# Late key tiles asked for first, and two products of a sample batch in another order

## The chip, the cores and the metric

The kernel runs on one core of one Trainium2 chip. The time is device microseconds of one launch; the median of several launches counts, and lower is better.

## The reference

Two trunk layers of a hybrid decoder, for a prompt of 512 rows and for 8 sample sequences ("batches" below) of 8 new rows each, every one with a past of 2048 rows:

```python
def _mixers_sample(h, pool_cmp, pool_sel, buf_win, buf_dil, page_table, ...):
    q_a, kv_c, kv_s, kv_w, gate, q_b, kv_b = _project(h, w_in)
    kvc = _compress(concatenate([gather(pool_cmp), kv_c]), pe, w1, w2)     # MLP over chunks of 32 raw rows
    blocks = _sel_blocks(concatenate([gather(pool_sel), kv_s]))
    o_cmp, o_sel = _nsa_global(q_a, pos, kvc, blocks, slopes_a)           # compressed, and top 16 blocks
    o_win = _window_sample(q_a, win_all, n_win, slopes_a)                 # last 512 rows
    o_dil = _dilated_sample(q_b, dil_all, n_dil, slopes_b)                # (128,1), (512,4), (2048,16)
    y = _merge(o_cmp, o_sel, o_win, gate, o_dil, w_out)
```

`_nsa_global` sums the compressed branch's probabilities over the heads of a group into an importance per block of 64 rows and chooses the 16 best blocks. `_dilated_sample` attends over three classes of keys, at distances 1, 4 and 16. `gather` reads 16 pages of 128 rows through a page table. Prompt attention, an output projection and a squared-ReLU MLP complete a layer.

## The kernel before

Each layer has four stages: projections, prompt attention, the 8 sample batches one after another, then output projection and MLP. The engines' programs are written out by hand, each with its own order; counting semaphores tie them together (`name.at(it, k)` is the k-th event of batch `it`; its `ev` and `load_sem` are events of engines and of transfers). The sample batches are a hardware loop of 7 on every engine, with the eighth written behind it.

*TensorE in a batch* (`batch(it, more)`): the dilated scores of one tile and of class 1 (L1242; then the event kda_used), of four more tiles, the new rows' scores (L1259); the compressed keys and values (L1266, L1272); scores against compressed, window and new keys (L1279 to L1284); the importance product (L1290), which needs the group sums that VectorE scales from the compressed probabilities; the late dilated class, four key tiles again on line L1242, which completes bank TD_SD; the transposed compressed probabilities (L1296); selected scores (L1302); transposes of window and dilated probabilities (L1312, L1320); the dilated value products (L1334, L1336) and window ones (L1343); transposes of the selected probabilities (L1353 to L1357). Then come the first products of the compression of the *next* batch (`compress(0, 0, 3)`, L1223), which wait until all 16 raw tiles of that batch have landed; the selected values (L1369, L1373, event oa_full); the rest of the compression (L1223) with the output in its midst (L1381, L1386).

*SyncE in a batch* asks for all tiles on one queue, in this order: it reads the 16 page numbers of the next batch into registers (`page_numbers`, L484), waits for the compression to be done with the old raw tiles (h_full), asks for raw tiles 0 and 1 (`load_raw`, L487, 128 KB each), waits for kda_used and asks for the 4 late key tiles (`load_dilated_k_rest`, L510, 1024 KB, over tiles of class 1), asks for raw tiles 2 to 8, waits for TD_SD and asks for the next batch's first nine key tiles (`load_dilated_k`, L505 and L506, 2304 KB), raw tiles 9 to 15, then the window and value tiles (L502, L513), and after oa_full the 16 selected tiles (L487).

*VectorE in a batch*: copies and negated scores of the compressed and window branches, the scaled group sums (L1833), the new rows' scores; then the block choice from the importance product (L1842 to L1851: sums, two rounds of the 8 largest, a mask, event s_mask); then the dilated scores from TD_SD with their least value (L1813 and L1807, L1809, L1858); then the copies of the transposed probabilities (L1860, L1863 to L1868), which TensorE's transposes and value products wait for. GpSimd turns the mask into a bias (L883), which VectorE needs for the selected scores. ScalarE computes the exponentials (L733).

Of the kernel before, what the change touches and what calls it, by code (L numbers as in the profile page):

```python
# [22 lines left out]
ALU = mybir.AluOpType  # L23
ACT = mybir.ActivationFunctionType
X = mybir.AxisListType.X
# [56 lines left out]
TD_SD, TD_PTC, TD_PTW, TD_PTD, TD_PTS, TD_N = 0, 1, 2, 3, 4, 6  # L82
# [6 lines left out]
ND_TILES, ND_A = 13, 5  # L89
# [98 lines left out]
def build(nc, i, o):  # L188
    ctx = ExitStack()
    with ctx:  # L190
        def sb(name, *shape, dt=F32):
            return ctx.enter_context(nc.sbuf_tensor(name, list(shape), dt))

        def load_sem(name, per):
            return Count(ctx, nc, name, per, 16)

        def ev(name, per):
            return Count(ctx, nc, name, per)


        const = {n: sb("c_" + n, *a.shape) for n, a in constants().items() if n in FIRST}
# [25 lines left out]
        stat = sb("stat", P, 64)  # L227
        sm = sb("sm", P, 64)
# [7 lines left out]
        def part(at, *shape, rows=slice(0, P)):  # L236
            n = int(np.prod(shape))
            v = zone[rows, at:at + n]
            if len(shape) == 1:
                return v  # L240
            names = "abcd"[:len(shape)]
            return v.rearrange(f"p ({' '.join(names)}) -> p {' '.join(names)}",
                               **dict(zip(names[1:], shape[1:])))
# [36 lines left out]
        s_d = part(m + 2048, 448)  # L280
# [21 lines left out]
        bank = [ctx.enter_context(nc.psum_tensor(f"bank{n}", [P, 512], F32)) for n in range(8)]  # L302
# [24 lines left out]
        for n in range(NZ):  # L327
# [22 lines left out]
        kda_ld, kdb_ld = load_sem("dilated_ka_loaded", 2), load_sem("dilated_kb_loaded", 1)  # L350
        vd_ld = load_sem("dilated_v_loaded", 1)
        td_full, td_used = ev("bank01_full", TD_N), ev("bank01_used", TD_N - 1)
# [30 lines left out]
        waits_taken_sp, waits_taken_act, waits_taken_pool, waits_taken_pe, waits_taken_dve = (  # L383
            ctx.enter_context(nc.semaphore(f"waits_taken_{e}")) for e in ("sp", "act", "pool", "pe", "dve"))
# [32 lines left out]
        def _(sp):  # L417
# [10 lines left out]
            with sp.Fori(0, DEPTH) as l:  # L428
# [54 lines left out]
                def page_numbers(b):  # L483
                    return [sp.value_load(pages[0:1, ds(b * NPG + g, 1)], min_val=0, max_val=POOL - 1) for g in range(NPG)]  # L484

                def page_rows(page, g, cache, dst, sem):
                    sp.dma_start(dst[:, g, :], i[cache][L, ds(page, 1)].rearrange("o q p f -> (o q p) f")).then_inc(  # L487
                        sem.sem, 16)

                def of_batch(name, b):  # L490
                    return i[name][L, ds(b, 1)].rearrange("o q p g f -> (o q p) g f")

                def load_raw(page, groups):
                    for g in groups:
                        page_rows(page[g], g, "cache_kv_cmp", raw.rearrange("p (g f) -> p g f", g=NPG), raw_ld)
# [8 lines left out]
                def load_dilated_k(b):  # L504
                    sp.dma_start(kda, of_batch("dilated_k", b)[:, 0:ND_A, :]).then_inc(kda_ld.sem, 16)  # L505
                    sp.dma_start(kdb, of_batch("dilated_k", b)[:, ND_A:ND_A + 4, :]).then_inc(kdb_ld.sem, 16)  # L506

                def load_dilated_k_rest(b):
                    sp.wait_ge(kda_used.sem, kda_used.at(l * NB + b, 1))
                    sp.dma_start(kda[:, 0:4, :], of_batch("dilated_k", b)[:, ND_A + 4:, :]).then_inc(kda_ld.sem, 16)  # L510
# [8 lines left out]
                page = page_numbers(0)  # L519
# [12 lines left out]
                load_dilated_v(0)  # L532
                with sp.Fori(0, NB - 1) as b:
                    it = l * NB + b
                    page = page_numbers(b + 1)
                    sp.wait_ge(h_full.sem, h_full.at(it, 2))
                    sp.sem_inc(waits_taken_sp, 1)
                    load_raw(page, range(0, 2))
                    load_dilated_k_rest(b)
                    load_raw(page, range(2, 9))  # L540
                    sp.wait_ge(td_full.sem, td_full.at(it, TD_SD + 1))
                    load_dilated_k(b + 1)
                    load_raw(page, range(9, NPG))
                    sp.wait_ge(win_pv.sem, win_pv.at(it, 1))
                    sp.wait_ge(od_full.sem, od_full.at(it, 1))
                    load_window(b + 1)
                    load_dilated_v(b + 1)
                    sp.wait_ge(oa_full.sem, oa_full.at(it, 1))
                    sp.sem_inc(waits_taken_sp, 1)
                    load_selected(page)  # L550
# [363 lines left out]
        def _(pe):  # L914
# [3 lines left out]
            def rows_transposes():  # L918

                for t in range(NT):  # L920
                    R = ROWS[t]
                    pe.wait_ge(x_ld[t].sem, x_ld[t].at(0, 1))
                    for half in range(2):
                        if t >= 2:
                            pe.wait_ge(x_put.sem, x_put.at(0, 2 * (t - 2) + half + 1))
                            pe.sem_inc(waits_taken_pe, 1)
                        B = bank[2 * (t % 2) + half]
                        for j in range(4):
                            k = half * 4 + j
                            last = tr(B[:, j * P:j * P + R], x_rows[0:R, t, k * P:(k + 1) * P], ident[0:R, 0:R])  # L930
                        last.then_inc(x_tr.sem, 1)

            def norm_sums(r, odd, B):

                ones, S = const["all_ones"][:], B[:, 400:400 + NT]
                pe.wait_ge(sq_add.sem, sq_add.at(r, 3))
# [35 lines left out]
            def unit_operands(u):  # L972

                kind, c, j = UNITS[u]
                B = hT if kind == "out" else xT if kind == "up" else uT[c % 2]
                T = t_d if kind == "up" or kind == "down" and c == 3 else t_h
                return (lambda h, k: B[:, 4 * h + k, 0:HALF], lambda k: B[:, 4 + k, HALF:TOK], lambda q, k: T[:, q, k, :])

# [204 lines left out]
            with pe.Fori(0, DEPTH) as l:  # L1183
# [44 lines left out]
                def batch(it, more):  # L1228
# [17 lines left out]
                    def dilated_class(first):  # L1246

                        for p in range(4):
                            for g in range(4):
                                last = dilated_scores(first + g, p)  # L1250
                        return last
# [19 lines left out]
                    for k in range(2):  # L1271
# [12 lines left out]
                    mm(B[low, 64:128], q_a, kns[:], start=True, stop=True, skip_group_check=True).then_inc(  # L1284
                        sc_full.sem, 1)

                    B = bank[SC_BANK[SC_IMP]]
                    pe.wait_ge(s_gs.sem, s_gs.at(it, 1))
                    pe.sem_inc(waits_taken_pe, 1)
                    mm(B[:, 0:P], gs[:], s_c, start=True, stop=True).then_inc(sc_full.sem, 1)  # L1290

                    pe.wait_ge(kda_ld.sem, kda_ld.at(it, 2))
                    dilated_class(ND_A + 4).then_inc(td_full.sem, 1)
                    pe.wait_ge(td_used.sem, td_used.at(it, max(TD_PTC - 1, 0)))
                    pe.sem_inc(waits_taken_pe, 1)
                    tr(bank[TD_PTC % 2][:, 0:64], s_c, ident[0:64, 0:64]).then_inc(td_full.sem, 1)  # L1296
# [99 lines left out]
                with pe.Fori(0, NB - 1) as b:  # L1396
                    batch(l * NB + b, True)
# [26 lines left out]
        def _(dve):  # L1424
            begin(dve, "vector")
            V = nc.vector
# [299 lines left out]
            with dve.Fori(0, DEPTH) as l:  # L1726
# [73 lines left out]
                def batch(b):  # L1800

                    it = l * NB + b
                    order = Order(ch_s, it)
                    new, put = ds(b * 64, 64), ds(b * NS + SEQ, NS)
                    def new_scores(dst, src, bias, least):

                        V.scalar_tensor_tensor(dst, src, -1.0, bias, ALU.mult, ALU.add).then_inc(order.sem, 1)  # L1807
                        dve.wait_ge(order.sem, order.next())
                        return V.tensor_reduce(least, dst, X, ALU.min)  # L1809

                    def negated(dst, src, bias, least):

                        return V.tensor_tensor_reduce(dst, src, bias, -1.0, BIG, ALU.add, ALU.min, least)  # L1813

                    def small(n):
                        dve.wait_ge(sc_full.sem, sc_full.at(it, n + 1))
                        dve.sem_inc(waits_taken_dve, 1)
                        return bank[SC_BANK[n]]

                    def step(last):  # L1820
                        last.then_inc(order.sem, 1)
                        dve.wait_ge(order.sem, order.next())
                        dve.sem_inc(waits_taken_dve, 1)
# [13 lines left out]
                               sm[high, 23:24]).then_inc(sc_used.sem, 1)  # L1837
                    dve.wait_ge(sc_used.sem, sc_used.at(it, SC_NEW + 1))
                    V.tensor_reduce(stat[high, 24:25], sm[high, 22:24], X, ALU.min).then_inc(s_max.sem, 1)
                    imp = small(SC_IMP)[:, 0:P].rearrange("p (j c) -> p j c", c=4)  # L1840
                    sc_a, sc_b, sc_c, top = topk[:, 0:33], topk[:, 33:66], topk[:, 66:99], topk[:, 99:107]
                    step(V.tensor_reduce(sc_a[:, 0:32], imp, X, ALU.add))  # L1842
# [8 lines left out]
                    V.tensor_scalar(stat[high, 32:48], sc_b[high, 16:32], NEG / 2, NEG, ALU.is_gt, ALU.mult).then_inc(  # L1851
                        s_mask.sem, 1)

                    dve.wait_ge(td_full.sem, td_full.at(it, TD_SD + 1))
                    dve.sem_inc(waits_taken_dve, 1)
                    negated(s_d[:, 0:384], bank[TD_SD % 2][:, 0:384], const["b_dil"][:], sm[:, 24:25])
                    step(new_scores(s_d[:, 384:448], bank[TD_SD % 2][:, 384:448], const["nb_newd"][:, new], sm[:, 25:26]))
                    V.tensor_reduce(stat[:, 26:27], sm[:, 24:26], X, ALU.min).then_inc(td_used.sem, 1)  # L1858
                    dve.wait_ge(td_full.sem, td_full.at(it, TD_PTC + 1))
                    V.tensor_copy(ptc, bank[TD_PTC % 2][:, 0:64]).then_inc(td_used.sem, 1)  # L1860
                    dve.wait_ge(td_full.sem, td_full.at(it, TD_PTW + 1))
# [174 lines left out]
```

## Time and profile before

| | |
|---|---|
| median of 3 runs | 2606.39 us (2605.32 to 2615.37) |
| the profiled execution | 2605.86 us, span 2604.0 us |
| mean granted TensorE clock | 0.964 |
| TensorE busy | 2439.6 us, 94% |
| VectorE, ScalarE, GpSimd busy | 39%, 23%, 19% |
| first sample batch of layer 0 and of layer 1 starts | 457.67 and 1736.26 us from the span's start |
| last one | 768.07 and 2048.20 |

Times in rows are us from the start of the span. PE is TensorE and DVE is VectorE; SPq is SyncE's instruction queue, so a stretch of it in a chain is time that its own instructions took, reads and asks alike. A matmul of float32 appears as two instructions in the counts.

### The profile page before, as it was taken

The numbers are of one execution on the slowest core, as the hardware profiler recorded it, in microseconds if no ns is written. First come the engines' busy times: TensorE is split into PE (matmuls) and PEld (weight loads), VectorE is DVE, ScalarE is ACT, GpSimd is POOL, SyncE is SP. The second block draws the span as 40 slices with busy tenths as digits, with TensorE's granted clock in tenths as the row PEclk, the third lists the DMA queues.
The fourth block names the chain that finished last, engine by engine and source line by source line (L and its number), as shares of the span: only waits on it lengthen the run. The fifth ranks groups of instructions, "written<-read, shape, count | busy, mean of one in ns | idle before, by whom it ended". The sixth has DMA issues, their size and how long they took to land.

```text
span 2604.0 us, 44719 instructions
## 1 busy us (share of the span) xinstructions
PE 2439.6 (94%) x13806; PEld 1755.9 (67%) x13806; DVE 1023.8 (39%) x3087; ACT 598.9 (23%) x1498; POOL 504.4 (19%) x511
## 2 busy tenths in 40 slices
PE   7998999898989999999999989998898989999998
PEld 4545767676666777777745457677666667777776
DVE  2002776434345322335510147753434442323374
ACT  2101564111112332221111025530111123222202
POOL 0001010000004344434200011000000233433340
PEclk9997999898999999999999989999898999999999
DMA  9622001776775354544365310047676743544541
GB/s 329 232 104 91 1 0 66 259 286 229 289 268 204 133 201 167 198 178 152 150 242 177 134 51 1 0 174 271 227 285 231 283 178 151 199 178 159 202 167 37
DMA packets 126229, 448.23 MB, mean 172 GB/s; under 512 B 17665, under 2 KB 89218, under 8 KB 104962
## 3 DMA queue, kind: packets, MB, share of 16 engines
q1 hardware_dynamic: 118768, 433.23, 45.2%
q10 hardware_dynamic: 7314, 13.20, 1.4%
q8 instruction: 72, 1.18, 0.2%
q14 instruction: 75, 0.61, 0.1%
HBM read 435.76 MB, written 152.57 MB: 226 GB/s over the span
## 4 chain that ended last, share of the span: by engine, by line
PE 77%; SPq 7%; issue 6%; DVE 5%; DMA 3%; ACT 1%; DVEq 0%; ACTq 0%; POOLq 0%
PE bank L963 35%; PE bank L1046 15%; PE bank L1126 5%; SPq L487 4%; SPq L484 4%; PE bank L1154 3%; DMA zone<-in_dilated_k 3%; PE bank L1223 3%; PE bank L1334 2%; PE bank L1139 2%; PE bank L1302 1%; PE bank L1242 1%; PE bank L1369 1%; PE bank L1149 1%; PE bank L944 1%
## 5 line engine op out<-in xcount | busy, mean ns | idle before, releaser
L963 PE MATMUL bank<-zone,ring 128*128 128x288 f32 x1664 | 424.8, 407 | 8.0 <-DVE zone L1512 5.4
L1046 PE MATMUL bank<-ring,hT 128*128 128x512 f32 (+3 forms) x960 | 395.5, 566 | 6.8 <-ACTq L701 5.0
L963 PEld LDWEIGHTS bank<-zone,ring 128*128 128x128 f32 x1664 | 314.8, 190 | 101.0 <-DVE zone L1512 10.9
L963 PE MATMUL bank<-zone,w 128*128 128x288 f32 x1408 | 353.5, 406 | 0.0
L963 PEld LDWEIGHTS bank<-zone,w 128*128 128x128 f32 x1408 | 267.5, 190 | 73.9
L1046 PEld LDWEIGHTS bank<-ring,hT 128*128 128x128 f32 (+1 forms) x960 | 169.4, 181 | 200.6 <-issue 186.4
L1223 PE MATMUL bank<-ring,w 128*128 128x128 f32 x2048 | 239.6, 277 | 0.0
L1223 PEld LDWEIGHTS bank<-ring,w 128*128 128x128 f32 x2048 | 232.1, 192 | 2.4 <-issue 2.4
L812 POOL TENSOR_TENSOR w<-ring 128x512 f32<-128x512 f32 x72 | 97.2, 1350 | 552.0 <-PE bank L963 311.0
L680 ACT ACTIVATE zone<-zone,stat 128x32 f32<-128x32 f32 (+4 forms) x256 | 128.4, 502 | 165.2 <-DVE stat L1658 163.3
L617 ACT COPY zone<-bank 128x288 f32<-128x288 f32 x72 | 28.7, 399 | 562.8 <-PE bank L963 534.7
L1126 PE MATMUL bank<-zone 128*128 128x512 f32 (+3 forms) x384 | 150.0, 474 | 0.2
L1154 PE MATMUL bank<-zone 128*128 128x128 f32 (+1 forms) x960 | 141.8, 279 | 0.4
L963 PE MATMUL bank<-xT,ring 128*128 128x288 f32 x512 | 135.3, 407 | 1.9 <-ACT zone L617 1.9
L883 POOL TENSOR_TENSOR zone<-constants,stat 128x1024 f32<-128x1024 f32 x16 | 30.3, 1896 | 513.2 <-DVE stat L1851 513.2
L1154 PEld LDWEIGHTS bank<-zone 128*128 128x128 f32 x960 | 123.1, 193 | 8.5 <-issue 7.0
L1242 PE MATMUL bank<-zone 128*32 128x128 f32 (+1 forms) x1664 | 77.9, 319 | 47.4 <-DMA zone<-in_dilated_k 47.4
L1658 DVE CUSTOM_DVE_ANT_0 zone<-bank,zone 128x32 f32<-128x32 f32 (+4 forms) x256 | 106.5, 416 | 36.6 <-PE bank L1126 22.8
L963 PEld LDWEIGHTS bank<-xT,ring 128*128 128x128 f32 x512 | 97.1, 191 | 29.6 <-ACT zone L617 2.9
L733 ACT ACTIVATE zone<-zone,stat 64x128 f32<-64x128 f32 (+1 forms) x64 | 48.6, 760 | 286.1 <-DVEq L1882 83.8
L815 POOL TENSOR_TENSOR w<-w,ring 128x512 f32<-128x512 f32 x72 | 109.7, 1523 | 13.5 <-POOL w L812 13.5
L609 ACT ACTIVATE ring<-ring,gains 128x256 f32<-128x256 f32 x256 | 105.3, 495 | 0.0
(240 smaller groups left out, 2926.9 us busy)
## 6 DMA issues: line engine op xcount, KB each, us to landing
out_dil_s<-in_state_kv_dil SPq DMA_DIRECT2D x48, 2720.0 KB, 11.9
ring<-in_w_units SPq DMA_DIRECT2D x72, 1024.0 KB, 4.8
zone<-in_dilated_v SPq DMA_DIRECT2D x16, 3328.0 KB, 11.2
ring<-in_cache_kv_cmp SPq DMA_DIRECT2D x256, 128.0 KB, 4.4
ring<-in_cache_kv_sel SPq DMA_DIRECT2D x256, 128.0 KB, 5.8
zone<-in_dilated_k SPq DMA_DIRECT2D x32, 1024.0 KB, 7.4
ring<-in_w_in SPq DMA_DIRECT2D x10, 2048.0 KB, 8.0
zone<-in_dilated_k SPq DMA_DIRECT2D x16, 1280.0 KB, 5.5
```

Of the source, the lines that this page charges most:

```text
L484: return [sp.value_load(pages[0:1, ds(b * NPG + g, 1)], min_val=0, max_val=POOL - 1) for g in range(NPG)]
L487: sp.dma_start(dst[:, g, :], i[cache][L, ds(page, 1)].rearrange("o q p f -> (o q p) f")).then_inc(sem.sem, 16)
L609: last = nc.scalar.activation(w_[:, h, k], w_[:, h, k], ACT.Copy, scale=gain_of(l * 2 + 1, 4 * h + k))
L680: nc.scalar.activation(p_sb[:, m % 4, 0:w], p_sb[:, m % 4, 0:w], ACT.Exp, scale=-1.0, bias=stat[:, 16 + m % 4:17 + m % 4], accum_out=stat[ ...
L815: nc.gpsimd.tensor_tensor(c_[:, 1], c_[:, 0], w_[:, 0], ALU.subtract).then_inc(s_comb.sem, 1)
L963: last = mm(dst[:, 0:HALF], lhs[:, k, :], rhs(k), start=first and k == 0, stop=(k == 3), skip_group_check=True)
L1046: last = mm(dst, hT[:, k, t * P:t * P + ROWS[t]], ring[:, n % 2, k * CH:k * CH + width], start=start and k == 0, stop=stop and k == KT - 1)
L1126: mm(bank[m % 2][:, 0:w], q[:, m % 4 * P:(m % 4 + 1) * P], kT[:, 0:w], start=True, stop=True).then_inc(a_s.sem, 1)
L1154: last = mm(dst, p_pt[:, m % 2, c * P:(c + 1) * P], v, start=(c == 0), stop=(c == w // P - 1))
L1223: last = mm(out[:, k, first:first + P], w1[:, s, j, :], rawt[:, :, s, k, j % 8, :], start=(j == 0 and k == 0), stop=(j == 15 and k == 1), ...
L1242: return mm(S[32 * g:32 * g + M, e * P:(e + 1) * P], strips[:, a, at:at + M], tile[:, p * P:(p + 1) * P], start=(j == 0 and p == 0), stop= ...
L1658: V.tensor_tensor_reduce(p_sb[:, m % 4, 0:w], bank[m % 2][:, 0:w], bias, -1.0, BIG, ALU.add, ALU.min, stat[:, 16 + m % 4:17 + m % 4]).then ...
```

## The change

Three moves, nothing added and nothing removed. SyncE waits for kda_used and asks for the late key tiles before it reads the page numbers, and then asks for raw tiles 0 to 8 in one go. TensorE takes the late dilated class ahead of the importance product. VectorE takes the dilated scores ahead of the block choice.

```diff
@@ SyncE, in the loop over batches @@
                     it = l * NB + b
+                    load_dilated_k_rest(b)
                     page = page_numbers(b + 1)
                     sp.wait_ge(h_full.sem, h_full.at(it, 2))
                     sp.sem_inc(waits_taken_sp, 1)
-                    load_raw(page, range(0, 2))
-                    load_dilated_k_rest(b)
-                    load_raw(page, range(2, 9))
+                    load_raw(page, range(0, 9))
                     sp.wait_ge(td_full.sem, td_full.at(it, TD_SD + 1))
                     load_dilated_k(b + 1)
                     load_raw(page, range(9, NPG))
@@ TensorE @@
+                    pe.wait_ge(kda_ld.sem, kda_ld.at(it, 2))
+                    dilated_class(ND_A + 4).then_inc(td_full.sem, 1)
                     B = bank[SC_BANK[SC_IMP]]
                     pe.wait_ge(s_gs.sem, s_gs.at(it, 1))
                     pe.sem_inc(waits_taken_pe, 1)
                     mm(B[:, 0:P], gs[:], s_c, start=True, stop=True).then_inc(sc_full.sem, 1)
 
-                    pe.wait_ge(kda_ld.sem, kda_ld.at(it, 2))
-                    dilated_class(ND_A + 4).then_inc(td_full.sem, 1)
@@ VectorE @@
                     V.tensor_reduce(stat[high, 24:25], sm[high, 22:24], X, ALU.min).then_inc(s_max.sem, 1)
+                    dve.wait_ge(td_full.sem, td_full.at(it, TD_SD + 1))
+                    dve.sem_inc(waits_taken_dve, 1)
+                    negated(s_d[:, 0:384], bank[TD_SD % 2][:, 0:384], const["b_dil"][:], sm[:, 24:25])
+                    step(new_scores(s_d[:, 384:448], bank[TD_SD % 2][:, 384:448], const["nb_newd"][:, new], sm[:, 25:26]))
+                    V.tensor_reduce(stat[:, 26:27], sm[:, 24:26], X, ALU.min).then_inc(td_used.sem, 1)
                     imp = small(SC_IMP)[:, 0:P].rearrange("p (j c) -> p j c", c=4)
...
                         s_mask.sem, 1)
 
-                    dve.wait_ge(td_full.sem, td_full.at(it, TD_SD + 1))
-                    dve.sem_inc(waits_taken_dve, 1)
-                    negated(s_d[:, 0:384], bank[TD_SD % 2][:, 0:384], const["b_dil"][:], sm[:, 24:25])
-                    step(new_scores(s_d[:, 384:448], bank[TD_SD % 2][:, 384:448], const["nb_newd"][:, new], sm[:, 25:26]))
-                    V.tensor_reduce(stat[:, 26:27], sm[:, 24:26], X, ALU.min).then_inc(td_used.sem, 1)
                     dve.wait_ge(td_full.sem, td_full.at(it, TD_PTC + 1))
```

## Rows read from the trace of the kernel before

**Rows 1.** The page's chain that ended last, share of the span by engine

```profile
PE 77%; SPq 7%; issue 6%; DVE 5%; DMA 3%; ACT 1%; DVEq 0%; ACTq 0%; POOLq 0%
```

**Rows 2.** The list of waits: who waited for whom, total us, times, longest

```profile
PE bank L1242 <- DMA zone<-in_dilated_k: 47.4, 14, 5.1
```

**Rows 3.** The chain in order of time, third batch of layer 0: start, us, what

```profile
540.40 0.27 SPq L484
...
552.30 5.71 DMA zone<-in_dilated_k
```

**Rows 4.** TensorE's timeline, third batch and the fourth's start: start, us, instructions

```profile
546.29 2.94 PE L1242 MATMUL bank<-zone 128*128 128x128 f32 x72
...
552.07 0.28 PE L1283 MATMUL bank<-knw,q_s 128*64 128x64 f32 x2
...
558.06 1.93 PE L1242 MATMUL bank<-zone 128*32 128x128 f32 x32 [3.72 <-DMA zone<-in_dilated_k]
...
564.48 2.11 PE L1334 MATMUL bank<-zone 128*128 128x512 f32 x10 [0.84 <-DVE zone L1868]
...
572.35 0.38 PE L1357 MATMUL bank<-stat,constants 128*128 128x1 f32 x2
572.59 1.58 PE L1223 MATMUL bank<-ring,w 128*128 128x128 f32 x12
...
590.76 2.94 PE L1242 MATMUL bank<-zone 128*128 128x128 f32 x72
```

**Rows 5.** SyncE's timeline, third batch: its asks for transfers

```profile
551.08 0.91 SPq L487 DMA_DIRECT2D ring<-in_cache_kv_cmp  x2
...
560.24 0.33 SPq L505 DMA_DIRECT2D zone<-in_dilated_k  x1
...
561.33 3.71 SPq L487 DMA_DIRECT2D ring<-in_cache_kv_cmp  x7
```

**Rows 6.** Transfers, 564.5 to 564.9: KB, median us to landing

```profile
ring<-in_cache_kv_cmp SPq DMA_DIRECT2D x1, 128.0 KB, 6.1
```

**Rows 7.** The same, 1485 to 1496: 16 raw tiles with nothing ahead

```profile
ring<-in_cache_kv_cmp SPq DMA_DIRECT2D x16, 128.0 KB, 2.2
```

**Rows 8.** TensorE's timeline: first and last batch of each layer

```profile
457.67 2.94 PE L1242 MATMUL bank<-zone 128*128 128x128 f32 x72
...
768.07 2.94 PE L1242 MATMUL bank<-zone 128*128 128x128 f32 x72
...
1736.26 2.94 PE L1242 MATMUL bank<-zone 128*128 128x128 f32 x72
...
2048.20 2.94 PE L1242 MATMUL bank<-zone 128*128 128x128 f32 x72
```

**Rows 9.** SyncE's timeline, last batch of layer 0

```profile
770.34 0.33 SPq L510 DMA_DIRECT2D zone<-in_dilated_k  x1
```

**Rows 10.** VectorE's timeline, third batch: block choice, then dilated scores

```profile
555.11 0.29 DVE L1842 TENSOR_REDUCE topk<-bank 128x32 f32<-128x128 f32 x1
...
557.78 0.17 DVE L1851 TENSOR_SCALAR stat<-topk 64x16 f32<-64x16 f32 x1
560.21 0.56 DVE L1813 CUSTOM_DVE_ANT_0 zone<-bank,constants 128x384 f32<-128x384 f32 x1 [2.26 <-PE bank L1242]
...
561.32 0.15 DVE L1858 TENSOR_REDUCE stat<-sm 128x1 f32<-128x2 f32 x1
```

**Rows 11.** Windows: PE, PEld, DVE, ACT, POOL busy, granted clock, DMA share, GB/s

```profile
471.00:472.00 1.00, 1.00 (x6) 0.06 (x2) 0.07 (x1) 0.69 (x2) 0.67 (x1) 0.50 0.85 348
...
561.00:562.00 1.00, 1.00 (x6) 0.31 (x4) 0.51 (x3) 0.50 (x1) 0.00 (x0) 0.92 1.03 184
```

**Rows 12.** TensorE's timeline, first batch: the late class

```profile
466.90 1.94 PE L1242 MATMUL bank<-zone 128*32 128x128 f32 x32 [1.18 <-DMA zone<-in_dilated_k]
```

**Rows 13.** L1302, first batch (0.50), then third: ns min/median/max, first to last

```profile
L1302 PE MATMUL bank<-ring,q_s x8: 964/1061/1113, 469.1 to 471.7; 128*64 128x512 f32 x8
...
L1302 PE MATMUL bank<-ring,q_s x8: 592/604/1097, 560.2 to 562.0; 128*64 128x512 f32 x8
```

## The prediction

> **What bounds the kernel now.** I read the page's chain first: TensorE holds 77% of it, and SyncE's queue (SPq) 7%, which is odd for a queue that only asks for tiles [rows 1]. The list of waits then says where TensorE stands still for data: 14 times for the late key tiles, 47.4 us in all [rows 2]. Both belong to the sample batches, 8 in each layer, so I took one of them apart, the third of layer 0. I count from S, the moment its first dilated product starts (546.29).
>
> The chain of that batch runs through SyncE, not through TensorE: SyncE reads 16 page numbers from S-5.9 (540.40) on [rows 3], asks for the first raw tile at S+4.8 (551.08) [rows 5], 10.7 us after the first read, and for the late key tiles at S+6.0 (552.30), which land 5.7 us later [rows 3]. TensorE had finished the small products before that, all but the importance product, at about S+6.1, and starts the late class at S+11.8 (558.06). It reaches its next raw-dependent product (L1223, three steps of the next batch's compression) at S+26.3 (572.59), and the next batch starts at 590.76, 18.17 us after that [rows 4]. So a batch is 26.3 + 18.17 = 44.5 us. Over all, the 7 intervals of layer 0 take 768.07 - 457.67 = 310.40 us and those of layer 1 take 311.94, together 622.3, mean 44.45 [rows 8].
>
> Layer norms, prompt attention and the MLP are untouched by the diff. All of the change is in these 14 intervals and the two last batches.
>
> **The change part by part.** *Late key tiles first.* SyncE now waits for kda_used before it reads any page number. In a last batch of a layer, where nothing stands between SyncE and that wait already, the ask goes out at 770.34, S+2.27 [rows 9]. With the 5.7 us of [rows 3] the tiles land at S+8.0 in place of S+11.8. That is 3.8 us, and it is the intended gain.
>
> *What is moved behind it.* The 16 page reads no longer lie in the time before S, when SyncE has nothing else to do. They start when the ask has been issued: S+2.27 plus 0.33 for the instruction plus about 0.2. Then 10.7 us [rows 3, 5] to the first raw tile: S+13.5, where it was S+4.8. Nine raw tiles follow. Seven take 3.71 us and two 0.91, with 0.33 of it the last one's own, so the pitch is 0.56 to 0.58 [rows 5]; nine take 4.9, and a wait that is long satisfied 0.2. So the next batch's key tiles are asked for at S+18.65, where they were asked for at S+13.95 (560.24) [rows 5]. The order behind them is unchanged: two key transfers, seven raw tiles. Today the last of these seven is asked for at 561.33 + 6 x 0.56 = 564.7 and lands 6.1 us later, at 570.8 [rows 5, 6], which is 10.6 us after the first key transfer was asked for. Moved as a block, the last raw tile lands at S+18.65 + 10.6 = S+29.25.
>
> Is 10.6 us right? A raw tile alone lands in 2.2 us [rows 7], so 4 of the 6.1 us are queueing behind 2.3 MB of keys. That queue comes along with the block. The nine tiles ahead are 128 KB at a pitch of 0.57, slower than the engines can take, so they leave at most a microsecond of backlog: S+29.0 to S+30.2. The Trainium skill (DMA: Bandwidth & Descriptors, "Queues, rings and completion order") says that an engine consumes the descriptors of a ring in order; by it the raw tiles cannot overtake the keys, and the trace agrees as far as 6.1 against 2.2 us shows it.
>
> *Who waits.* TensorE's L1223 needs all 16 raw tiles of the next batch. Today they are there 1.8 us before it (570.8 against 572.59) [rows 4, 6]. That slack is smaller than the 4.7 us by which the asks move. And TensorE now comes early.
>
> *TensorE and VectorE between.* The late class starts at S+8.0 and takes 1.93, so its bank is full at S+9.9, ahead of the importance product. VectorE's dilated scores take 1.26 us (560.21 to 561.47) and its block choice 2.84 (555.11 to 557.95) [rows 10]. Today the choice lies in TensorE's wait and costs nothing. With the new order it comes after the scores: 10.1 + 1.26 + 2.84 = S+14.2. The copies of the transposed probabilities stand behind it on VectorE, and TensorE's value products (L1334) behind these. They cannot start before S+14.2, and have no reason to start after today's S+18.2 (564.48) [rows 4]; with two transposes and copies behind the choice I take S+15.9. So TensorE is ready for L1223 between S+22.3 and S+26.3, likely S+24.0. Either way the raw tiles at S+29.25 come last, and both reorderings (importance product, block choice) cost and gain nothing in these 14 intervals: the wait for raw tiles covers them. If that cover were gone, they would decide between 22.3 and 26.3. In the two last batches no raw tile is waited for; there the choice behind the scores costs perhaps 0.4 us each, taken as 1 us in all.
>
> *The sum without the clock.* A batch becomes 29.35 + 18.17 = 47.5 us. 14 x 47.5 = 665, against 622.3: +43 us, and 1 for the last batches: +44. With S+29.0 to S+30.2 it is +39 to +56.
>
> *The clock.* TensorE would stand still for about 5.3 us ahead of the compression. Today it stands still ahead of the late class; the granted clock is then at its lower level (0.50, 1.2 of 2.4 GHz) and comes back in the slice 561 to 562, so 3 us after the work resumed at 558.06 [rows 4, 11]. In the first batch it resumed at 466.90 [rows 12] and was still at 0.50 in the slice 471 to 472 [rows 11], some 5.4 us. The late class shows little of that, for its products are small; the selected-score products (L1302) do: median 1061 ns at the lower level, 604 at the higher [rows 13], a factor of 1.76. After the change the low stretch falls on compression products and the selected values, which stand back to back. Of 3.0 to 5.4 us at the lower level 43% is lost: 1.3 to 2.3 us a batch, 1.6 taken. 14 x 1.6 = 22. The lower bound is nothing, if the clock does not fall there or comes back at once. The Trainium skill (TensorE: Matmul & The Clock Gate, "Wait — 56ns, not 53.3ns?") has products of 128 columns at 106.7 ns cold and 55.6 warm, start to start; by it an estimated 48% of the stretch would be lost, 1.4 to 2.6 us a batch.
>
> In all +66 us. The profiled execution took 2605.86 and the median of the three runs is 2606.39, so it makes no difference which I add to: 2672 us, 2.5% slower.
>
> SyncE itself does not become later still: the ask for the selected tiles waits for the selected output (some 4 to 5 us after L1223), takes 8 us and is over some 4 us before the next S; its own next ask waits for kda_used at S+1.9.
>
> **The rivals.** *Slower, but the clock costs nothing* (the mechanism above alone): 2606 + 44 = 2650. For it: compression products also wait for their weights, so they may be less bound by the clock than L1302 is. Against it: L1302 lost 43% of its speed [rows 13].
>
> *Slower still*: each resumption costs the full 2.3 us, or the raw backlog is the whole microsecond and more: 14 x (30.3 + 18.17 + 2.3) = 711, +89 and more, 2695 to 2715.
>
> *Faster, the raw tiles hidden.* If the page reads are quick once SyncE is out of the other waits, or the raw tiles land before TensorE asks, a batch is 24.0 + 18.17 = 42.2: 14 x 42.2 = 590, -32, so 2574. It decides in favour of the change from the point where the last raw tile lands before S+26.3, that is 2.95 us earlier than I have it; the full gain needs 5.3, half of the page reading. Against it: the reads are one chain of SyncE instructions, 10.7 us [rows 3, 5], with nothing in them that waits for another engine.
>
> *The raw tiles do not queue behind the keys.* The last is asked for at 18.65 + 1.1 + 3.4 = S+23.1 and lands 2.2 us later as in [rows 7]: S+25.3, a batch of 43.6, 14 x 43.6 = 610, -12: 2595. Against it: 6.1 us in [rows 6].
>
> *No change*: the last raw tile at S+26 to S+26.8 by some mixture, 2606 give or take 10.
>
> **How the numbers follow.** A change below 0.5% (13 us) can hardly be told from none. Chances: forecast (2655 to 2695) 0.62; no clock cost (2640 to 2655) 0.20; slower still (over 2695) 0.09; tiles not queued 0.04; raw tiles hidden 0.03; no change 0.02. That is slower 0.91, same 0.02, faster 0.07. The range leaves out the last three, and a little above: 2640 to 2702.
>
> **What would show it.** In the profile after: SyncE's L510 at S+2.3 in every batch and page reads behind it; the wait of TensorE for in_dilated_k down from 3.4 to about 2 us a batch; a new wait of TensorE at L1223 for in_cache_kv_cmp of about 5 us, 14 times, some 70 us in all; batches of 47.5 to 49.5 us; the low clock at that wait and after it. The chain should go from kda_used through SyncE's reads (L484) and the raw tiles to L1223. The last batches should differ by less than a microsecond. I am wrong if L1223 finds its tiles there: then either the reads took far less than 10 us or the tiles overtook the keys. I am wrong in the size if the clock stays high through the wait (2650) or stays low through the compression (2700).

## The result, and the profile after

| | before | after |
|---|---|---|
| runs | 4: 2605.32 to 2623.88 us, median 2610.88 | 4: 2689.37 to 2701.53 us, median 2694.14 |
| profiled execution, its span | 2605.86, 2604.0 us | 2701.53, 2699.7 us |
| mean granted clock | 0.964 | 0.953 |

The ratio is 1.031, interval 1.027 to 1.036: slower by some 83 us. The forecast was 2672 (ratio 1.025), the range 2640 to 2702.

The chain of the changed kernel by engine, against [rows 1]: TensorE's share has fallen from 77 to 64%, SyncE's and the transfers' have risen by 2 and 1 points. The shares listed add up to 99% there and to 87% here, so this view is only a first hint.

```profile
PE 64%; SPq 9%; issue 5%; DMA 4%; DVE 4%; ACT 1%; DVEq 0%; ACTq 0%; POOLq 0%
```

In its list of waits the one for late key tiles, 47.4 us in [rows 2], is smaller, and a larger one has appeared in front of the compression (L1222, which was L1223). Nearly every line number of the changed kernel is one lower.

```profile
PE bank L1222 <- DMA ring<-in_cache_kv_cmp: 75.3, 14, 7.0
...
PE bank L1241 <- DMA zone<-in_dilated_k: 27.3, 16, 4.1
```

TensorE's timeline, third batch of layer 0 as in [rows 4]; S is now 567.06:

```profile
567.06 2.94 PE L1241 MATMUL bank<-zone 128*128 128x128 f32 x72
...
574.22 1.08 PE L1241 MATMUL bank<-zone 128*32 128x128 f32 x32 [1.10 <-DMA zone<-in_dilated_k]
...
581.92 3.34 PE L1333 MATMUL bank<-zone 128*128 128x512 f32 x10 [0.84 <-DVE zone L1867]
...
591.26 0.38 PE L1356 MATMUL bank<-stat,constants 128*128 128x1 f32 x2
596.75 2.93 PE L1222 MATMUL bank<-ring,w 128*128 128x128 f32 x12 [5.10 <-DMA ring<-in_cache_kv_cmp]
...
616.26 2.94 PE L1241 MATMUL bank<-zone 128*128 128x128 f32 x72
```

The late class starts at S+7.2 (it was 11.8), TensorE is ready for the compression at S+24.6 (it was 26.4), and gets its raw tiles at S+29.7. SyncE's timeline of the same batch, against [rows 5, 9]:

```profile
569.39 0.33 SPq L510 DMA_DIRECT2D zone<-in_dilated_k  x1
580.54 4.87 SPq L487 DMA_DIRECT2D ring<-in_cache_kv_cmp  x9
585.75 0.33 SPq L505 DMA_DIRECT2D zone<-in_dilated_k  x1
586.26 0.33 SPq L506 DMA_DIRECT2D zone<-in_dilated_k  x1
586.83 3.87 SPq L487 DMA_DIRECT2D ring<-in_cache_kv_cmp  x7
```

The ask for the late tiles is out at S+2.3. Then nothing is asked for during 11 us while SyncE reads page numbers; the first raw tile goes at S+13.5, the key tiles at S+18.7. The last raw tile's row, asked for at 586.83 + 3.87 - 0.33 = 590.37, answers to [rows 6]:

```profile
ring<-in_cache_kv_cmp SPq DMA_DIRECT2D x1, 128.0 KB, 6.3
```

It lands at 596.67, and L1222 starts at 596.75. The chain of the changed kernel in order of time shows the same path, from the ask for the late tiles through the page reads (L484) to the compression:

```profile
569.39 0.33 SPq L510
569.78 0.07 SPq L484
...
579.92 0.15 SPq L484
580.33 0.10 SPq L487
...
590.37 6.34 DMA ring<-in_cache_kv_cmp
596.75 2.93 PE bank L1222 x12
```

The batches, from the start of the first to that of the last, take 352.13 us in layer 0 (464.70 to 816.83) and 354.24 in layer 1 (1789.54 to 2143.78): 706.4 against 622.3 [rows 8], +84.0 of the 95.7 us between the two profiled spans. Another 7.0 us lie ahead of the first batch of layer 0, where the programs are the same, and 4.5 between the last batch of layer 0 and the first of layer 1. Neither can be put down to the change: over the fourteen traces of this document the first batch starts anywhere from 450.9 to 464.7, and the stretch between the layers' batches takes 965.4 to 977.5 us. What follows the last batch is equal (555.8 and 555.9).

### The profile page after: what moved, and what is told of

Same layout as the page of the kernel before. It is cut to its first block, busy times and chain, and to the rows that moved or that the text cites. A ratio compares the mean times of both kernels' runs of the same rounds, so it can differ in the third digit from the quotient of the medians.

```text
span 2699.7 us, 44719 instructions
## 1 busy us (share of the span) xinstructions
PE 2481.4 (92%) x13806; PEld 1786.1 (66%) x13806; DVE 1025.2 (38%) x3087; ACT 599.5 (22%) x1498; POOL 503.8 (19%) x511
## 4 chain that ended last, share of the span: by engine, by line
PE 64%; SPq 9%; issue 5%; DMA 4%; DVE 4%; ACT 1%; DVEq 0%; ACTq 0%; POOLq 0%
PE bank L962 33%; PE bank L1222 9%; PE bank L1045 7%; SPq L484 4%; SPq L487 4%; DMA ring<-in_cache_kv_cmp 3%; PE bank L1125 3%; PE bank L1153 2%; PE bank L1368 2%; PE bank L1138 1%; PE bank L1241 1%; PE bank L1148 1%; PE bank L943 1%; PE bank L1380 0%; DVE zone L1657 0%
## 5 line engine op out<-in xcount | busy, mean ns | idle before, releaser
L962 PEld LDWEIGHTS bank<-zone,ring 128*128 128x128 f32 x1664 | 314.8, 190 | 101.0 <-DVE zone L1511 10.8
L1222 PE MATMUL bank<-ring,w 128*128 128x128 f32 x2048 | 258.4, 289 | 75.3 <-DMA ring<-in_cache_kv_cmp 75.3
L1222 PEld LDWEIGHTS bank<-ring,w 128*128 128x128 f32 x2048 | 249.1, 203 | 78.9 <-DMA ring<-in_cache_kv_cmp 76.5
L814 POOL TENSOR_TENSOR w<-w,ring 128x512 f32<-128x512 f32 x72 | 109.6, 1522 | 13.5 <-POOL w L811 13.5
L818 POOL TENSOR_TENSOR w<-ring,w 128x512 f32<-128x512 f32 x72 | 100.0, 1389 | 12.8 <-POOL ring L815 10.7
```

The source lines that it names most:

```text
L814: nc.gpsimd.tensor_tensor(c_[:, 1], c_[:, 0], w_[:, 0], ALU.subtract).then_inc(s_comb.sem, 1)
L818: nc.gpsimd.tensor_tensor(c_[:, 2], w_[:, 1], c_[:, 1], ALU.subtract).then_inc(s_comb.sem, 1)
L962: last = mm(dst[:, 0:HALF], lhs[:, k, :], rhs(k), start=first and k == 0, stop=(k == 3), skip_group_check=True)
L1222: last = mm(out[:, k, first:first + P], w1[:, s, j, :], rawt[:, :, s, k, j % 8, :], start=(j == 0 and k == 0), stop=(j == 15 and k == 1), ...
```

## The experiments

Each ran on one chip with the kernel before and is given as a ratio to it, with its 95% interval. The numbers of batches are read off TensorE's timeline; "ready" is the end of the last product ahead of the compression, counted from the batch's start.

**SyncE as before, both reorderings kept** (e1). The diff takes back the move on SyncE:

```diff
-                    load_dilated_k_rest(b)
                     page = page_numbers(b + 1)
                     sp.wait_ge(h_full.sem, h_full.at(it, 2))
                     sp.sem_inc(waits_taken_sp, 1)
-                    load_raw(page, range(0, 9))
+                    load_raw(page, range(0, 2))
+                    load_dilated_k_rest(b)
+                    load_raw(page, range(2, 9))
```

> SyncE's order is that of the kernel before; TensorE's and VectorE's new orders are kept. Theory A (the page reads behind kda_used are the cause, the two reorderings only ride along): the late key tiles land at S+11.8 as before, no wait for raw tiles at the compression. The reordering is no longer covered: in the changed kernel TensorE is ready for the compression 14.7 to 16.3 us after the late class ended, against 12.7 before, so a batch is 2 to 3.5 us longer, 14 of them: +28 to +50 us, about 2640. Theory B (the reorderings cost nothing): within 5 us of the kernel before. Theory C (the reorderings carry the loss): over 2680.

Measured: 1.0099 (1.0065 to 1.0134), median 2637.89. In 10 of the 14 batches with a successor the late class starts at S+11.2 to 11.9 and TensorE is ready at S+27.7 to 28.5; none waits at the compression. The absolute number of theory A is met (about 2640), the cost that it gives is not: the kernel before took 2617.37 on this chip, and the 14 intervals take 644.8 us against 622.3, so 1.6 us a batch where A had 2 to 3.5. B and C fall: without their cover the reorderings cost 1%, and they don't carry the change's 3%.

**SyncE's move alone** (e2): the same lines the other way, in the kernel before.

> Only SyncE's new order; TensorE and VectorE as before. Theory A: the wait for raw tiles covers what the reorderings cost, so this is as slow as the changed kernel: the first compression product at S+30 in every batch, +75 to +90 us over the kernel before, about 2690. Theory C (the reorderings carry a share of the loss): 2665 or less.

Measured: 1.0336 (1.0284 to 1.0389), median 2697.24. The compression starts at S+29.6 to S+31.1 in every batch. Its list of waits:

```profile
PE bank L1222 <- DMA ring<-in_cache_kv_cmp: 68.1, 14, 6.8
...
PE bank L1241 <- DMA zone<-in_dilated_k: 3.9, 3, 1.8
```

So SyncE's move makes all of the loss by itself. The 68.1 us here and 75.3 in the changed kernel differ because TensorE came to the wait later here (ready at S+23.6 to 26.3, in the changed kernel 23.2 to 26.6), not because the tiles came sooner.

**Each reordering alone**, SyncE as before (e10, e11): the diffs are the change's TensorE part alone and its VectorE part alone.

> The kernel before with TensorE's move alone (late class ahead of the importance product), SyncE and VectorE as before. Theory A: the importance product now also waits for the late key tiles (S+11.8), so VectorE does the block choice after them and the dilated scores after that; TensorE is ready at about S+29 instead of S+26.3: 14 x 2.7 = +38 us, 2640 to 2655, more than both moves together cost (+1.0%). Rival: as before, within 5 us.

> The kernel before with VectorE's move alone (dilated scores ahead of the block choice), SyncE and TensorE as before. Theory A: the choice waits behind the scores for the late tiles as it does with both moves, so the cost is that of both, +1.0%, about 2637 on a kernel before of 2610. Rival: the cost of both moves comes from TensorE's alone, and this one is within 5 us of the kernel before.

Measured: TensorE's move alone 1.0258 (1.0228 to 1.0287), VectorE's alone 1.0090 (1.0054 to 1.0127). The second is as expected. The first costs more than the 2640 to 2655 I gave: 2679.9. Its fourth batch (S = 602.55), TensorE's and VectorE's timelines and windows of it:

```profile
614.03 1.93 PE L1242 MATMUL bank<-zone 128*32 128x128 f32 x32 [5.42 <-DMA zone<-in_dilated_k]
...
623.40 3.91 PE L1334 MATMUL bank<-zone 128*128 128x512 f32 x10 [0.84 <-DVE zone L1868]
```

```profile
616.84 0.29 DVE L1842 TENSOR_REDUCE topk<-bank 128x32 f32<-128x128 f32 x1 [5.53 <-PE bank L1292]
...
619.72 0.56 DVE L1813 CUSTOM_DVE_ANT_0 zone<-bank,constants 128x384 f32<-128x384 f32 x1
```

```profile
625.00:627.00 2.00, 2.00 (x9) 0.15 (x8) 0.53 (x4) 0.00 (x0) 0.00 (x0) 0.50 0.57 190
```

VectorE stands idle 5.5 us for an importance product that now queues behind the late tiles, then does choice and scores in a row, and the value products start at S+20.9, which is where a readiness at S+29 puts them. What the expectation left out is that TensorE's clock is then at its lower level: the ten value products take 3.91 us instead of 2.11 [rows 4]. Put together the two moves cost 1.0%, less than TensorE's alone. VectorE then does the scores while it waits for the importance product, and the value products start at S+19.7 on average in place of S+20.9. That is 1.2 of the 3.1 us a batch between the two runs; the other 1.9 come after the start of the value products, which take 2.11 us in most batches of e1, at the higher level.

**Twelve of the sixteen page numbers read ahead of the wait** (e3 in the changed kernel, e4 in the kernel before):

```diff
...
+                    page = page_numbers(b + 1, range(0, 12))
                     load_dilated_k_rest(b)
-                    page = page_numbers(b + 1)
+                    page = page + page_numbers(b + 1, range(12, NPG))
                     sp.wait_ge(h_full.sem, h_full.at(it, 2))
                     sp.sem_inc(waits_taken_sp, 1)
                     load_raw(page, range(0, 9))
```

> The changed kernel, but SyncE reads 12 of the 16 page numbers before it waits for kda_used and the other 4 after the ask for the late key tiles. Theory A: the raw asks come 12 x 0.64 = 7.7 us earlier, the last raw tile lands at S+22, before TensorE is ready (S+23.2 to S+24.6, as in the changed kernel). No wait for raw tiles, batches of 41.4 to 42.8 us, 14 of them 580 to 599 against 622: 2568 to 2587. Theory D (the raw tiles are late because the transfers are slow, not because they are asked for late): a wait of 3 us and more stays, over 2640.

> SyncE as in the run with split reads, TensorE and VectorE in the order of the kernel before. Theory A with the reorderings as a cost of their own: TensorE is ready at S+23.4 as in the last batches of the kernel before, where the late tiles were there in time; batches of 41.6 us, 582 in all, -40: about 2567, and up to 15 us faster than with the new orders. Theory E (taking the late class first is worth its place once nothing else is late): slower than with the new orders by 3 us or more.

Measured: 0.9884 (0.9845 to 0.9923), median 2585.72, with the new orders; 0.9928 (0.9898 to 0.9959), median 2596.08, with the old. SyncE's timeline of e3, fourth batch (S = 589.07):

```profile
591.42 0.34 SPq L510 DMA_DIRECT2D zone<-in_dilated_k  x1
594.75 4.86 SPq L487 DMA_DIRECT2D ring<-in_cache_kv_cmp  x9
599.95 0.33 SPq L505 DMA_DIRECT2D zone<-in_dilated_k  x1
```

Late tiles at S+2.35 *and* raw tiles at S+5.7, where the changed kernel had 13.5. The wait for raw tiles is gone (0.4 us, once). That settles the cause: same transfers, same sizes, same order; only the time at which twelve reads are made differs, and 3.1% slower becomes 1.2% faster.

e4 missed its number: batches of 41.6 to 41.9 us are there (three of them), but most take 44.3, and its 14 intervals take 609.7 us against 598.3 in e3. By the letter that is theory E, but e7 and e9 below, where the clock stays up, speak against a worth of the order by itself. Two batches of that one run, TensorE's timeline, S = 543.52 and S = 1904.33:

```profile
552.71 3.41 PE L1302 MATMUL bank<-ring,q_s 128*64 128x512 f32 x8
...
556.61 0.49 PE L1312 MATMUL bank<-c_ident,zone 64*128 64x64 f32 x5 [0.49 <-DVE stat L1858]
...
558.88 2.11 PE L1334 MATMUL bank<-zone 128*128 128x512 f32 x10 [0.84 <-DVE zone L1868]
```

```profile
1913.52 1.94 PE L1302 MATMUL bank<-ring,q_s 128*64 128x512 f32 x8
...
1917.43 0.49 PE L1312 MATMUL bank<-c_ident,zone 64*128 64x64 f32 x5 [1.97 <-DVE stat L1858]
1918.21 1.00 PE L1320 MATMUL bank<-c_ident,zone 128*128 128x128 f32 x4 [0.29 <-ACT zone L733]
1920.05 3.91 PE L1334 MATMUL bank<-zone 128*128 128x512 f32 x10 [0.84 <-DVE zone L1868]
```

```profile
554.00:555.00 1.00, 1.00 (x4) 0.24 (x2) 0.62 (x4) 0.00 (x0) 0.00 (x0) 0.50 0.89 228
...
1920.00:1922.00 2.00, 1.95 (x2) 0.50 (x2) 1.50 (x7) 0.00 (x0) 0.00 (x0) 0.50 0.98 413
```

In the second batch the granted clock is at its lower level (0.50 in the window) while the value products run. The same code was 2.7 us longer. No transfer is late there; the clock is what is left. The first batch has a low stretch as well, but earlier, over the selected scores (3.41 us in place of 1.94). There it costs nothing, for TensorE then waits for VectorE less (0.49 in place of 1.97 us). What a low stretch costs depends on the work that it falls on.

**Is it the clock?** In the changed kernel TensorE gets 24 products that nobody reads, ahead of its wait for raw tiles (e6):

```diff
                     if more:
+                        for _ in range(24):
+                            mm(bank[HID_BANK[0]][:, 0:P], w1[:, 0, 0, :], ident[:], start=True, stop=True,
+                               skip_group_check=True)
                         pe.wait_ge(raw_ld.sem, raw_ld.at(it + 1, NPG))
```

> The changed kernel with 24 products of 128x128 that nobody reads, placed on TensorE ahead of its wait for the raw tiles (5.4 us of work where it stands idle 5.4 us); the results are overwritten. Theory H (the clock falls because TensorE stands idle, and the compression then runs at the lower level): the granted clock stays at 1.0 there, the rest of the batch takes 18.2 instead of 20.5 us, the first compression product stays at S+30: 14 x 2.3 = 32 us faster than the changed kernel, about 2662. Theory I (the low stretch has another cause or the compression is bound by its weights): no gain, or a loss of up to 10 us where the fill outlasts the wait.

Measured: 1.0222 (1.0182 to 1.0261), median 2671.82, where the changed kernel has 1.0314 (1.0265 to 1.0363). Its TensorE timeline and windows, third batch (S = 556.21):

```profile
580.66 5.60 PE L1360 MATMUL bank<-c_ident,w 128*128 128x128 f32 x48
586.10 1.57 PE L1222 MATMUL bank<-ring,w 128*128 128x128 f32 x12
```

```profile
586.00:588.00 2.00, 2.00 (x23) 1.88 (x23) 0.00 (x0) 0.00 (x0) 0.00 (x0) 1.00 1.10 469
```

The last raw tile of this batch, asked for at 579.66, lands 6.3 us later, at S+29.8, and the compression starts at S+29.9, when the unread products end. The clock stays at 1.00, the first twelve instructions take 1.57 instead of 2.93 us, and the rest of the batch 18.2 instead of 20.5 in 13 of the 14 batches (19.8 in the other). Theory H, and 24 wasted products a batch pay: from the first batch's start to the last one's the two layers take 680.8 us instead of 706.4. That is 25.6 of the 32 us expected: the compression starts 0.4 us later than in the changed kernel on average (30.35 against 29.97), and in one batch, where the tiles came 2.65 us after the unread products had ended, the granted clock fell to 0.50 again, which is the 19.8. The two ratios' intervals only just stand apart; the batches are the firmer reading.

**The value tiles behind the raw tiles** (e5):

```diff
                     load_window(b + 1)
+                    sp.wait_ge(raw_ld.sem, raw_ld.at(it + 1, NPG))
                     load_dilated_v(b + 1)
```

> The changed kernel, but SyncE asks for the next batch's value tiles (3328 KB) only when all its raw tiles have landed. In the changed kernel the last raw tile landed 11.6 us after the first key transfer was asked for, not the 10.6 of the kernel before, and there the value tiles were asked for before the raw tiles had landed. Theory F (the value tiles share the engines with the raw tiles ahead of them): the first compression product moves from S+30.0 to S+29.3 to 29.5, 14 x 0.5 to 0.7 = 7 to 10 us faster than the changed kernel, about 2685. Theory G (transfers behind don't matter; the longer time is the backlog of the nine raw tiles ahead): the product stays at S+30, same time.

Measured: 1.0341 (1.0302 to 1.0380); the compression still starts at S+29.6 to S+30.2, but for one batch. Theory G: 3.3 MB asked for behind the raw tiles do not delay them by more than 0.2 us (from the ask for the keys to the compression 11.0 us on average, in the changed kernel 11.2; the 11.6 in the expectation is near the longest of its batches). That the backlog of the nine tiles ahead makes the rest of the difference is left over by this, and was not tried by itself.

**The gaps filled** (e7, e8, e9): unread products, on a free bank, in TensorE's gaps, on top of the split reads.

```diff
+                    def fill(n):
+                        for _ in range(n):
+                            mm(bank[7][:, 0:P], const["both_halves"][:], ident[:], start=True, stop=True, skip_group_check=True)
...
+                    fill(6)
                     pe.wait_ge(s_gs.sem, s_gs.at(it, 1))
```

> The kernel with split page reads and the old orders, with 6, 7 and 3 unread products in TensorE's three gaps of a batch (before the importance product, before the window transposes, before the value products). In the run without them most batches had a low stretch from S+14 to S+21 and were ready at S+26.2, the others at S+23.5. Theory H: no low stretch, ready at S+23.5 in every batch, 16 x 2.2 = 35 us at most and 25 likely faster than without: about 2572 against a kernel before of 2610. Theory I: the same as without, 2596, or slower.

> The kernel with split page reads and the new orders, with 5, 4, 4 and 3 unread products in TensorE's four gaps (before the late class, before the window transposes, before the dilated transposes, before the value products). Theory H: ready at S+23.3 in every batch, 16 x 1.2 = about 19 us faster than without: 2565 to 2570. Theory I: the same as without, 2586, or slower. If the order matters by itself, this run and the one with the old orders differ by more than 5 us.

> The filled kernel with the new orders, with the second group of 4 unread products moved: from behind the selected scores to between their two halves, where TensorE's gap of 1.1 us is. In the run before, the misplaced group made TensorE ready at S+24.1. Expected: ready at S+23.2 to S+23.4, batches of 41.4 us, 14 x 0.7 = 10 us faster than that run, and 0 to 4 us faster than the filled kernel with the old orders, too little to tell apart. If the order matters by itself the two differ by more than 8 us.

> The filled kernel with the old orders once more, beside its rival on one chip: 0.987 of the kernel before.

Measured, in this order: 0.9868 (0.9836 to 0.9900), 0.9912 (0.9881 to 0.9944), 0.9822 (0.9787 to 0.9856) and, for the old orders again, 0.9837 (0.9806 to 0.9868). With the old orders every batch but the first of a layer takes 41.6 to 41.7 us; the 44.3 of e4 are gone. e8 missed: its median, 2586.42, is that of the unfilled e3, as theory I had it, although its 14 intervals are a little shorter (595.8 against 598.3 us). Its second group stood behind the selected scores, where there is no gap, and TensorE was ready at S+24.2 in steady batches. Moved between their halves (e9), where the gap is, it is 23.2, as expected, and all batches but the first two of a layer take 41.25 us. A batch of e9, S = 1896.88, in windows of 6 us: TensorE busy and clock at 1.00 throughout.

```profile
1903.00:1909.00 6.00, 5.97 (x63) 3.73 (x64) 4.53 (x21) 1.81 (x6) 0.00 (x0) 1.00 0.76 227
1909.00:1915.00 6.00, 5.72 (x43) 3.25 (x46) 4.02 (x19) 0.26 (x1) 2.97 (x8) 1.00 0.97 380
```

e9 (2567.02) and the filled old orders (2566.21) cannot be told apart; both beat the kernel before by 1.6 to 1.8% and the changed one by 4.6 to 4.8% (0.9822 or 0.9837 over 1.0314). Their 14 intervals agree too, 584.7 and 584.9 us, so the order has no worth of its own that these runs can show. The same filled kernel ran on two chips, e7 and e7b: its two profiled executions are 9 us apart, but their intervals only 0.5 (584.4 and 584.9), so the difference lies in stages that no run touched.

## Why the prediction was right, and where its size was off

*What bounds the kernel.* Right: the chain through SyncE's page reads. The split reads move nothing else, and take the changed kernel from 3.1% slower to 1.2% faster than the kernel before.

*The late tiles.* Right in the ask (S+2.27 forecast, S+2.33 measured). They landed in 4.8 us, not the 5.7 taken, so the class started at S+7.2, not 8.0. It did not matter, as forecast, because the wait had moved.

*What is moved behind the reads.* Right to a tenth: first raw tile at S+13.5 (13.5 measured), next keys at S+18.65 (18.7). The Trainium skill (DMA: Bandwidth & Descriptors, "Queues, rings and completion order") has the descriptors of a ring consumed in order; the raw tiles behind the keys landed 6.3 us after their ask in the row above, against 2.2 alone [rows 7], which agrees but does not prove the order.

*When the last raw tile lands.* I had it 10.6 us after the ask for the keys; the first term that was small. In the third batch it was 10.9 (585.75 to 596.67), and over the 14 batches the compression started 11.2 us after that ask. The compression started at S+29.5 to S+30.5, mean 29.97 over the 14 batches, where I had 29.35, within my bounds of S+29.0 to 30.2 on average. That is 14 x 0.6 = 9 us. e5 excludes the value tiles behind as the cause of more than a third of it; the backlog of the nine raw tiles ahead, which I had bounded at a microsecond, is what is left, and is not shown.

*TensorE and VectorE between.* Right that they ride along: e2, without them, is as slow as the change. Right in the bounds: value products at 581.92, S+14.9 (bounds 14.2 and 18.2; I took 15.9). A second low stretch falls on them here (3.34 us in place of 2.11), which I had not thought of; the wait for raw tiles covers it. e1, with their cover gone, costs 1%, 1.6 us a batch. In the last batches, where I had 1 us for both and called a microsecond each a sign against me, TensorE was ready at S+24.95 and S+24.57 against 23.41 and 23.43 before: 2.7 us in all.

*The clock.* The mechanism right, and the second term too small. I took 1.6 us a batch with 1.3 to 2.3 as bounds; the rest of a batch took 20.49 us on average instead of 18.17, so 2.3, the upper bound: 14 x 0.7 = 10 us more. Two things were off. The factor: I read 1.76 off L1302, and compression products lose more, 2.93 against 1.58 us for twelve, a factor of 1.85. And the tail, which weighs more: 1.6 us at 43% stand for 3.7 us at the lower level, nearer to the shorter one of the two stretches I had seen; 2.3 us at 48% stand for an estimated 4.8. It differs from batch to batch. In the third batch, resumed at 596.75, the clock still reads 1.00 deep into the wait and is back in the slice 599 to 600; the rest took 19.51 us, 1.34 more than 18.17:

```profile
594.00:596.00 2.00, 0.00 (x0) 0.00 (x0) 0.00 (x0) 0.00 (x0) 0.00 (x0) 1.00 1.13 385
...
599.00:600.00 1.00, 1.00 (x12) 0.78 (x12) 0.00 (x0) 0.00 (x0) 0.00 (x0) 0.70 1.11 479
```

In the second batch of the changed kernel (resumed at 546.24) the windows show the lower level until after 551:

```profile
550.00:551.00 1.00, 1.00 (x14) 1.00 (x12) 0.00 (x0) 0.00 (x0) 0.00 (x0) 0.50 1.05 453
551.00:552.00 1.00, 1.00 (x16) 1.00 (x14) 0.00 (x0) 0.00 (x0) 0.00 (x0) 0.59 0.99 426
```

In that batch the rest took 20.82 us, 2.65 more than 18.17, which is 48% of the 5.6 us from 546.24 to 551.8 (at 0.59, some 0.8 us of the last slice are at the lower level). The Trainium skill (TensorE: Matmul & The Clock Gate, "Wait — 56ns, not 53.3ns?") has 106.7 ns cold and 55.6 warm for 128 columns. By these an estimated 48% is lost; here the page was nearer than my row, and the trace agrees with it.

*The sum.* Forecast +43 (batches), +22 (clock), +1: +66. Measured in the 14 intervals: 14 x (29.97 + 20.49) = 706.4, +84. Forecast with the clock they were 14 x (29.35 + 18.17 + 1.6) = 688; the two mis-sized terms, 9 and 10 us, are the difference.

*The rivals.* That the clock costs nothing is excluded by e6: with the clock kept up and the raw tiles as late as before, the rest of a batch is 2.3 us shorter in 13 of 14. Tiles that overtake the keys, or hidden ones, are excluded by the 75.3 us of waiting. The rival *slower still* was close: its 2.3 us for each resumption is what was measured, and the median of 2694 lies just under its 2695.

## What to carry to other kernels

When an instruction that waits is moved to the front of a queue, everything behind it starts from that wait, also work that used to fill otherwise free time; look for the longest chain of the engine's own instructions behind it (here 16 register reads, 10.7 us) and do that work ahead of the wait. A wait that is taken off the bounding engine is worth only the distance to the next late arrival, so read the slack of each transfer (here 1.8 us) before moving its ask. And where TensorE has to stand idle, count the work after it at half the speed for some microseconds (here 2.9 and 5.6 in two batches), by the instructions that will be there; unread products in the gap can be cheaper than the gap.

## What the runs showed of the hardware that was not expected

Short gaps can set the period. In e4 TensorE had gaps of 1.5, 2.0, 0.3 and 0.8 us in a batch and next to no late transfer (1.3 us of waiting in all), and nine of its 14 intervals took 44.1 to 44.3 us with a low-clock stretch in the middle, 41.6 to 43.2 the others; with the gaps filled, 12 of 14 took 41.65. The kernel before, with a wait of 3.4 us for key tiles ahead of the late class, took nearly the same 44.3, but its value products ran in 2.11 us. So most of what the removal of the wait could give was taken back by a low stretch that now fell on the value products: removing the wait alone (e4) gained 0.7%, filling the gaps too gained 1.3 and 1.6% in two runs.

The 16 page reads and what stands around them took 10.7 us before and 10.8 after, 0.67 us each, ahead of the batch or in it. The Trainium skill (DMA: Bandwidth & Descriptors, "Latency and other measured facts") has a floor of about 600 ns for a `tensor_load`; if each read is one such load, the trace agrees.
